# B and C spread from transposed layouts, state rotation in two chunks, an earlier phase table, and a new mixer order

## The edit

The arrays of B and C reach the device with their last two axes exchanged, so that GpSimd writes the block matrices in the layout that TensorE reads (matrix_b, matrix_c); the transposes on TensorE and the copies on ScalarE are gone. The complex factor that went with B is multiplied into C instead (scaled_c). The phase table now covers all eight blocks for 128 tokens, and is used for both chunks of 128 tokens; between the chunks the scanned states are rotated by the eighth stored power, and passed on as the start of the next scan (carry). So a layer makes one table, and layer 1's is made once layer 0's merge is done. The order of taps, rotations, scans, low parts, gate units and sigmoids is new on VectorE, ScalarE and TensorE; the last gate unit follows the GLU product. Declarations and renamed masks are left out of the diff.

```diff
+            def matrix_b(l, half):
+                if l or half:
+                    pool.wait_ge(S_["pe_bu"], l * PER["pe_bu"] + 2 * half)
+                for c in range(2):
+                    o = b_mat[:, c].rearrange("p j (a s) -> p (j a) s", s=S)
+                    pool.tensor_tensor(
+                        o, b_raw[:, c, l, half:half + 1].to_broadcast([P, 8, S]),
+                        feature_mask[:].rearrange("p (g o) -> p g o", o=1).to_broadcast([P, 8, S]),
+                        ALU.mult).then_inc(S_["pool_b"], 1)
+
+            def matrix_c(l, half):
+                if l or half:
+                    pool.wait_ge(S_["pe_y"], l * PER["pe_y"] + half)
+                for c in range(2):
+                    o = c_mat[:, c].rearrange("p j (g h) -> p j g h", g=8)
+                    src = c_bar[:, c, half * HJ:(half + 1) * HJ]
+                    pool.tensor_tensor(
+                        o, src.rearrange("p j (o h) -> p j o h", o=1).to_broadcast([P, HJ, 8, GH]),
+                        state_mask[:, c].rearrange("p (j g o) -> p j g o", g=8, o=1).to_broadcast([P, HJ, 8, GH]),
+                        ALU.mult).then_inc(S_["pool_c"], 1)
+
+            def scaled_c(l):
+                j0 = l * NJ
+                f_re, f_im = (sm[:, k, j0:j0 + NJ].rearrange("p (j o) -> p j o", o=1).to_broadcast([P, NJ, GH])
+                              for k in (10, 11))
+                link(pool.tensor_tensor(c_bar[:, 0], c_raw[:, 0, l], f_re, ALU.mult))
+                link(pool.tensor_tensor(c_tmp[:, 0], c_raw[:, 1, l], f_im, ALU.mult))
+                link(pool.tensor_tensor(c_bar[:, 1], c_raw[:, 1, l], f_re, ALU.mult))
+                link(pool.tensor_tensor(c_tmp[:, 1], c_raw[:, 0, l], f_im, ALU.mult))
+                link(pool.tensor_tensor(c_bar[:, 0], c_bar[:, 0], c_tmp[:, 0], ALU.subtract))
+                link(pool.tensor_tensor(c_bar[:, 1], c_bar[:, 1], c_tmp[:, 1], ALU.add))
+
+            pool.wait_ge(g["mats_in"], 128)
+            matrix_b(0, 0)
...
+                    pool.wait_ge(S_["dve_merge"], l * PER["dve_merge"])
+                    pool.wait_ge(S_["dve_bu"], l * PER["dve_bu"])
...
+                cs, sn = phase[:, 0], phase[:, 1]
+                link(pool.memset(cs[:, :, 0:1], 1.0))
+                link(pool.memset(sn[:, :, 0:1], 0.0))
+                w, n = 1, 0
+                while w < HT:
+                    z_re, z_im = (rot_pow[:, c, n, j0:j0 + NJ].rearrange("p (j o) -> p j o", o=1)
+                                  .to_broadcast([P, NJ, w]) for c in range(2))
+                    tmp = [back_flat[:, a * NJ * w:(a + 1) * NJ * w].rearrange("p (j t) -> p j t", t=w)
+                           for a in range(2)]
+                    link(pool.tensor_tensor(tmp[0], cs[:, :, 0:w], z_re, ALU.mult))
+                    link(pool.tensor_tensor(tmp[1], sn[:, :, 0:w], z_im, ALU.mult))
+                    link(pool.tensor_tensor(cs[:, :, w:2 * w], tmp[0], tmp[1], ALU.subtract))
+                    link(pool.tensor_tensor(tmp[0], cs[:, :, 0:w], z_im, ALU.mult))
+                    link(pool.tensor_tensor(tmp[1], sn[:, :, 0:w], z_re, ALU.mult))
+                    last = pool.tensor_tensor(sn[:, :, w:2 * w], tmp[0], tmp[1], ALU.add)
+                    w, n = 2 * w, n + 1
+                    if w < HT:
+                        link(last)
+                    else:
+                        last.then_inc(S_["pool_phase"], 1)
+                        pool.wait_ge(S_["pool_phase"], (l + 1) * PER["pool_phase"])
+                if l:
+                    matrix_b(l, 0)
+                scaled_c(l)
+                matrix_c(l, 0)
...
                     for q in range(2):
                         pair = 2 * half + q
+                        if pair == 1:
+                            matrix_b(l, 1)
+                        if pair == 2:
+                            matrix_c(l, 1)
                         pool.wait_ge(S_["dve_scan"], l * PER["dve_scan"] + pair + 1)
-                        y_re, y_im = (state[:, c, 2 * q:2 * q + 2] for c in range(2))
-                        c_, s_ = (phase[:, c, 2 * q:2 * q + 2] for c in range(2))
-                        ta, tb = back_tmp[:, 0], back_tmp[:, 1]
+                        y_re, y_im = (chunks(state[:, c, 2 * q:2 * q + 2]) for c in range(2))
+                        c_, s_ = phases(pair)
+                        ta, tb = chunks(back_tmp[:, 0]), chunks(back_tmp[:, 1])
                         link(pool.tensor_tensor(ta, y_im, s_, ALU.mult))
                         link(pool.tensor_tensor(tb, y_re, s_, ALU.mult))
                         link(pool.tensor_tensor(y_re, y_re, c_, ALU.mult))
...
-                high_until(m0 + U_G + 6)
+                gate_sigmoids(l, 2, 3)
+                high_until(m0 + U_G + 5)
                 probs_out(l, 0)
+                gate_sigmoids(l, 3, 4)
+                attention_out(l, 0)
                 gate_sigmoids(l, 4, 5)
-                attention_out(l, 0)
-                mats(l, 1)
+                high_until(m0 + U_G + 7)
                 gate_sigmoids(l, 5, 6)
                 high_until(m0 + U_G + 8)
                 exps(l, 1)
                 gate_sigmoids(l, 6, 7)
+                high_until(m0 + U_G + 9)
                 probs_scaled(l, 1)
-                gate_sigmoids(l, 7, 9)
+                gate_sigmoids(l, 7, 8)
+                high_until(m0 + U_G + 10)
+                probs_out(l, 1)
+                gate_sigmoids(l, 8, 9)
                 high_until(m0 + U_G + 11)
-                probs_out(l, 1)
-                gate_sigmoids(l, 9, 10)
                 attention_out(l, 1)
-                gate_sigmoids(l, 10, 11)
-
                 act.wait_ge(S_["dve_z"], l * PER["dve_z"] + 2)
                 act.activation(ssm_g[:], ssm_z[:], ACT.Gelu_apprx_tanh).then_inc(S_["act_gelu"], 1)
+                gate_sigmoids(l, 9, 11)
                 act.wait_ge(S_["dve_ln"], l * PER["dve_ln"] + 3)
                 act.activation(ln_r[:], ln_r[:], ACT.Sqrt).then_inc(S_["act_ln"], 1)
-                gate_sigmoids(l, 11, 12)
+                act.wait_ge(S_["pe_glu"], l * PER["pe_glu"] + 2)
+                act.activation(ssm_sig[:], halves(5)[:, :], ACT.Sigmoid).then_inc(S_["act_glu"], 1)
                 act.wait_ge(S_["dve_ln"], l * PER["dve_ln"] + 4)
                 for a in range(2):
                     act.activation(conv_sig[:, a], conv_acc[:, a], ACT.Silu, scale=cols[:, l, LG + a:LG + a + 1],
                                    bias=cols[:, l, LB + a:LB + a + 1]).then_inc(S_["act_conv"], 1)
-                act.wait_ge(S_["pe_glu"], l * PER["pe_glu"] + 2)
-                act.activation(ssm_sig[:], halves(5)[:, :], ACT.Sigmoid).then_inc(S_["act_glu"], 1)
+                gate_sigmoids(l, 11, 12)
 
                 for i in range(4):
                     act.wait_ge(S_["dve_merge"], l * PER["dve_merge"] + i + 1)
...
 
                 half, q = pair // 2, pair % 2
-                dve.wait_ge(S_["pool_phase"], l * PER["pool_phase"] + half + 1)
+                dve.wait_ge(S_["pool_phase"], l * PER["pool_phase"] + 1)
                 dve.wait_ge(S_["pe_bu"], l * PER["pe_bu"] + pair + 1)
                 if pair == 2:
                     dve.wait_ge(S_["pe_y"], l * PER["pe_y"] + 1)
-                re, im = halves(4)[:, :], halves(5)[:, :]
-                c_, s_ = (phase[:, c, 2 * q:2 * q + 2] for c in range(2))
+                re, im = chunks(halves(4)), chunks(halves(5))
+                c_, s_ = phases(pair)
...
             def scan(l, pair):
                 q = pair % 2
-                for c in range(2):
-                    for a in range(2):
-                        j = l * NJ + 2 * pair + a
-                        y = state[:, c, 2 * q + a]
-                        step(dve.tensor_tensor_scan(y, sm[:, 3, j:j + 1].to_broadcast([P, T]), y, 0.0,
-                                                    ALU.mult, ALU.add),
-                             S_["dve_scan"] if c and a else g["dve_order"])
+                j = l * NJ + 2 * pair
+                by_re, by_im, carry = (rot_tmp[:, 0, 0, 4 * i:4 * i + 4].rearrange("p (c a) -> p c a", c=2)
+                                       for i in range(3))
+                for chunk in range(2):
+                    if chunk:
+                        last = state[:, :, 2 * q:2 * q + 2, HT - 1]
+                        z_re, z_im = (rot_pow[:, c, 7, j:j + 2].rearrange("p (o a) -> p o a", o=1).to_broadcast([P, 2, 2])
+                                      for c in range(2))
+                        step(dve.tensor_tensor(by_re, last, z_re, ALU.mult))
+                        step(dve.tensor_tensor(by_im, last, z_im, ALU.mult))
+                        step(dve.tensor_tensor(carry[:, 0], by_re[:, 0], by_im[:, 1], ALU.subtract))
+                        step(dve.tensor_tensor(carry[:, 1], by_re[:, 1], by_im[:, 0], ALU.add))
+                    for c in range(2):
+                        for a in range(2):
```

(150 more changed lines are left out.)

11 lines of the change are left out of this document (removed).

## The computation

```python
def s5_ssm(u, a_re, a_im, log_dt, b_re, b_im, c_re, c_im, d_skip, w_glu):
    ...
    lam = lax.complex(a_re, a_im)
    dt = jnp.exp(log_dt)[:, None]
    a_bar = jnp.exp(lam * dt)
    b_bar = ((a_bar - 1.0) / lam)[..., None] * b
    bu = jnp.einsum('blgh,gph->blgp', uf, b_bar)
    ...
    _, xs = lax.associative_scan(combine, (a_seq, bu), axis=1)   # x[t] = a_bar x[t-1] + bu[t]
    y = jnp.real(jnp.einsum('blgp,ghp->blgh', xs, c)) + d_skip * uf
    y = jax.nn.gelu(y.reshape(B, L, SSM_W))
    val, gate = jnp.split(y @ w_glu, 2, axis=-1)
    return val * jax.nn.sigmoid(gate)

for l in range(DEPTH):
    h = rmsnorm(x, g_mix[l])
    q, k, v, fz, u, cz, gz = split(h @ w_in[l] + b_in[l])
    att, ssm, conv = fox_attention(...), s5_ssm(...), conformer_conv(...)
    merged = (gates[:, :, 0] * (att @ w_att_out[l]) + gates[:, :, 1] * (ssm @ w_ssm_out[l])
              + gates[:, :, 2] * (conv @ w_conv_out[l]))
    x = x + merged @ w_o[l]
    x = x + channel_mixer(rmsnorm(x, g_ffn[l]))   # dense in layer 0, experts in layer 1
```

## Where the time went without the edit

| | value |
| --- | --- |
| median of 3 runs | 1722.94 us (1722.46 to 1723.65) |
| profiled execution, its own time | 1724.29 us |
| its span in the trace | 1722.6 us |
| TensorE matmul busy | 1641.1 us, 95% |
| TensorE weight load busy | 1426.6 us, 83% |
| VectorE busy | 1344.6 us, 78% |
| ScalarE busy | 1078.0 us, 63% |
| GpSimd busy | 261.6 us, 15% |
| mean granted TensorE clock | 0.981 of full |
| HBM read | 451.72 MB, 263 GB/s over the span |
| chain that ended last | PE 73%, DVE 13%, POOL 6%, issue 4%, ACT 3%, DMA 1% |

### Profiler output for the unedited kernel

The page is one execution under the profiler, slowest core; times in us unless marked ns, Lnnn a source line. Parts: engine busy times, 40 slices in busy tenths (PEclk is TensorE's granted clock), DMA queues, the critical chain, the costliest instruction groups (busy, mean ns, idle before and its releaser), DMA issues.

```text
span 1722.6 us, 23870 instructions
## 1 busy us (share of the span) xinstructions
PE 1641.1 (95%) x8992; PEld 1426.6 (83%) x8992; DVE 1344.6 (78%) x1139; ACT 1078.0 (63%) x1016; POOL 261.6 (15%) x322
## 2 busy tenths in 40 slices
PE   6987999999999799799999999999999999999997
PEld 6977888999898788588888888888888888888886
DVE  6996466444689656688998988988988988988987
ACT  6754435434576442576776776777777767767775
POOL 2977500000375740000000000000000000000000
PEclk9998999999999899899999999999999999999998
DMA  7532355556454233799999999999999999999993
GB/s 202 159 112 85 103 161 166 181 186 193 151 171 126 95 100 133 267 357 350 359 361 347 366 354 340 358 356 351 357 361 348 353 362 344 358 362 342 364 372 124
DMA packets 236946, 453.77 MB, mean 263 GB/s; under 512 B 13018, under 2 KB 87034, under 8 KB 236874
## 3 DMA queue, kind: packets, MB, share of 16 engines
q1 hardware_dynamic: 235861, 451.51, 75.0%
q0 software_dynamic: 736, 1.21, 0.3%
q10 hardware_dynamic: 277, 0.08, 0.0%
HBM read 451.72 MB, written 1.05 MB: 263 GB/s over the span
## 4 chain that ended last, share of the span: by engine, by line
PE 73%; DVE 13%; POOL 6%; issue 4%; ACT 3%; DMA 1%; SPq 0%; DVEq 0%; ACTq 0%; POOLq 0%
PE bank L1368 22%; PE bank L1370 21%; PE bank L1369 21%; PE bank L1364 6%; DVE conv_acc L1071 2%; DVE raw_lo L910 2%; PE bank L1648 1%; DVE arena L1042 1%; DVE unit_lo L1199 1%; POOL arena L535 1%; ACT unit_hi L822 1%; POOL arena L519 1%; ACT raw_hi L584 1%; POOL arena L515 1%; DMA arena<-in_w_in 1%
## 5 line engine op out<-in xcount | busy, mean ns | idle before, releaser
L1199 DVE TENSOR_TENSOR unit_lo<-arena,unit_hi 128x2048 fp32r<-128x2048 f32 x336 | 764.5, 2290 | 126.8 <-ACT unit_hi L822 126.2
L822 ACT ACTIVATE unit_hi<-arena 128x2048 fp32r<-128x2048 f32 x336 | 644.0, 1920 | 214.2 <-PE bank L1370 214.2
L1368 PE MATMUL bank<-unit_hi,picked_hi 128*128 128x512 f32 x896 | 354.5, 396 | 1.7 <-DVE unit_lo L1199 1.6
L1370 PE MATMUL bank<-unit_hi,picked_lo 128*128 128x512 f32 x896 | 349.6, 390 | 0.0
L1369 PE MATMUL bank<-unit_lo,picked_hi 128*128 128x512 f32 x896 | 349.0, 389 | 0.0
L1368 PE MATMUL bank<-hT_hi,raw_hi 128*128 128x256 f32 x960 | 278.2, 290 | 8.0 <-DVE hT_lo L957 5.8
L1369 PE MATMUL bank<-hT_lo,raw_hi 128*128 128x256 f32 x960 | 273.5, 285 | 0.0
L1370 PE MATMUL bank<-hT_hi,raw_lo 128*128 128x256 f32 x960 | 273.1, 285 | 0.0
L910 DVE TENSOR_TENSOR raw_lo<-arena,raw_hi 128x2048 fp32r<-128x2048 f32 x83 | 199.5, 2409 | 90.6 <-ACT raw_hi L584 89.7
L1368 PEld LDWEIGHTS bank<-unit_hi,picked_hi 128*128 128x128 f32 x896 | 168.3, 188 | 38.2 <-DVE unit_lo L1199 4.6
L1370 PEld LDWEIGHTS bank<-unit_hi,picked_lo 128*128 128x128 f32 x896 | 168.2, 188 | 36.0
(11 more groups left out here) (315 smaller groups left out, 1867.7 us busy)
## 6 DMA issues: line engine op xcount, KB each, us to landing
arena<-in_moe_w_gate SPq DMA_DIRECT2D x112, 1024.0 KB, 7.1
arena<-in_moe_w_up SPq DMA_DIRECT2D x112, 1024.0 KB, 7.1
arena<-in_moe_w_down SPq DMA_DIRECT2D x112, 1024.0 KB, 6.8
arena<-in_w_in SPq DMA_DIRECT2D x42, 1024.0 KB, 5.2
arena<-in_ffn_w_gate SPq DMA_DIRECT2D x11, 1024.0 KB, 5.3
arena<-in_ffn_w_up SPq DMA_DIRECT2D x11, 1024.0 KB, 5.3
arena<-in_ffn_w_down SPq DMA_DIRECT2D x11, 1024.0 KB, 5.1
arena<-in_w_o SPq DMA_DIRECT2D x8, 1024.0 KB, 5.0
```

Source lines behind the costliest of these rows:

```text
L822: act.activation(unit_hi[:, q], unit_raw[:, r], ACT.Copy).then_inc(g["split_hi"], 1)
L1199: dve.tensor_tensor(unit_lo[:, q], unit_raw[:, r], unit_hi[:, q].bitcast(F32), ALU.subtract).then_inc(g["split_lo"], 1)
L1368: pe.matmul(o, lhs_hi, rhs_hi, start=first, stop=False)
L1370: return pe.matmul(o, lhs_lo, rhs_hi, start=False, stop=last)
```

## Measured

Change in run time: -1.0%.

The changed kernel took 1705.67 us (median of 4 runs, 1704.84 to 1706.14) against 1723.3 us for the kernel before in the same comparison: the ratio is 0.9897, with a 95% interval of 0.988 to 0.9914. So it is 17.6 us faster, about half of the 37 us forecast, and just outside the range (1670 to 1704 us).

A forecast was written before the change was run, and what follows sets the result against it. TensorE was taken to bound the kernel at large, but to starve in both mixers during the state-space branch. Idle time 21.6, clock some 8 and transposes 9 us made about 38; 1722.9 - 37 = 1686 us, range 1670 to 1704 us.

The forecast's parts named there:

- smaller gaps: Beside the three starved TensorE stretches in the mixers: may yield some us more, taken to cancel VectorE's added work.
- the transposes, priced at 9 us: TensorE in the mixers: without 64 transposes of at least 0.14 us each it saves another 9 us.
- A table of 31 us on GpSimd: Second phase table in each layer's state-space chain, 130.15 to 161.2 us: some 31 us leave each chain.
- some 30 us in three stretches: TensorE in three 20 us mixer stretches: 21.6 us idle together, plus some 8 us from its lowered clock.
- the gap near 90 us: TensorE busy 12.42 of 20 us, as the first rotation stood behind twelve taps; the new order moves those taps behind it.
- the main risk: Mixers: new orders make engines wait for each other, and layer 0 starts late; about 1730 us, chance of slower 0.03.
- The added scans and small operations of VectorE: Mixers: twice as many half-length scans and four small operations per pair, unpriced, taken to cancel against gains beside the stretches.
- The prediction's own terms (21.6, 7.9 and 9.0 us): TensorE in the mixers: 21.6 us idle time, some 8 us lowered clock, 9 us transposes; about 38 us claimed.

## Looking back

### Why the prediction missed

The main cause of the gain is that the second phase table left the path of the state-space branch. With that table alone left out of the kernel before, it took 1697.5 us instead of 1723.5 us, 26 us less. The main cause of the gain being 17.6 us and not 37 is VectorE's price for it: a table of 128 tokens needs scans in two chunks and a carry, which the prediction set off against smaller gaps, at nothing. With whole scans put back alone, the changed kernel took 1690.83 us instead of 1705.67 us, 14.8 us less. The second cause is the transposes, priced at 9 us and worth 1.7 us.

Point by point:

- *A table of 31 us on GpSimd stands in each layer's chain, and TensorE can give back only what it lost, some 30 us in three stretches.* Right in kind and nearly in size, with two misses that made up for each other. Of those 30 us, 20.5 us (idle time and clock) lay in the two gaps that are the table's, and the kernel without the table gained 26 us, 12.9 us in layer 0 and 13.5 us in layer 1's mixer. The other 9.1 us lay in the gap near 90 us, which is the order's, and the order gave 5.4 us.
- *The gap near 90 us is due to the first rotation standing behind twelve taps, and the new order frees it.* Right: the first scans began at 89.97 instead of 97.35 us. With the old order put back, the changed kernel took 1711.09 us, so the whole new order is worth 5.4 us, and it did not slow the kernel, which the prediction named as the main risk. The scans came 7.4 us sooner, less than the 11.9 us that the twelve taps had taken, since earlier taps took longer: eight taps took 8.34 us from 65.25 us on, and the same eight took 3.28 us from 65.51 us on in the kernel before. GpSimd worked on the large products of its table just then, which stand earlier now; that they are the cause was not tested.
- *64 transposes of at least 0.14 us on TensorE give another 9 us.* Wrong. With transposes and copies left out of the kernel before alone, it took 1721.79 us, 1.7 us less and hardly to be told from none. They stood ahead of waits of TensorE and VectorE, and VectorE's wait for the table grew from 23.2 to 28.2 us instead. The prediction said that some of it would not show where VectorE is full; it was nearly all of it, and it was counted in full. What the transposes are worth once the table's wait is gone was not measured by itself.
- *The added scans and small operations of VectorE cancel against smaller gaps.* This is the step that failed by most. It was left without a price, though it is work on the chain itself. It measured 1.8 us a pair in the trace (4.70 instead of 2.90 us), 14.4 us for eight pairs, and 14.8 us of the kernel's time. That the last two agree so well is in part luck: in the traces 13.3 us lie in the two mixers (6.9 and 6.4 us). The part after the last mixer was 2.4 us shorter (1028.9 instead of 1031.3 us), though it runs the same instructions: a pause of VectorE of 2.29 us ahead of the final norm, with nothing shown to wait for, is there with chunked scans and not with whole ones. Why was not found.

The parts add up: 26 + 1.7 + 5.4 - 14.8 = 18.3 us, and 17.6 us was measured. That they do doesn't show that each would be the same in any order. The prediction's own terms (21.6, 7.9 and 9.0 us) come to 38.5 us, and its sum took 37 without saying why; that is a small part of the miss.

VectorE's work didn't cost by its amount, but by its place. With ten taps of each layer left out behind the last scan, the changed kernel took 1704.99 us, 0.7 us less; with ten left out ahead of the first rotation it took 1701.82 us, 3.9 us less, 3.6 of them in layer 0. The chain of waits had run through the late taps too, but TensorE's gate units, attention and state output reached the next step at nearly the same time (180.22 us, the taps at 180.30 us).

### What to carry to other kernels

When a long step leaves the chain, price in the same breath what the change puts onto the engine that the chain runs through next, at the trace's own cost of one operation: here eight pairs at 1.8 us came to 14.4 us, more than half of the 26 us won. Work taken from an engine ahead of a wait of that engine can be worth almost nothing while the wait itself ends no sooner: here 64 transposes gave 1.7 us. And a line in the chain of waits is worth its length only if no second path ends with it; leaving that work out for one run tells which it is.

### What the runs showed of the hardware

A scan of half the length costs 61% of the whole one. From the lists of one line, duration in ns as min/median/max; first the changed kernel:

```profile
L1055 DVE TENSOR_TENSOR_SCAN arena<-sm,arena x64: 424/483/911, 90.0 to 582.8; 128x128 f32<-128x128 f32 x64
```

and the kernel before:

```profile
L1042 DVE TENSOR_TENSOR_SCAN arena<-sm,arena x32: 691/691/694, 97.3 to 614.1; 128x256 f32<-128x256 f32 x32
```

From 691 to 424 ns, 128 elements fewer save 267 ns, which leaves some 157 ns that don't depend on the length, an estimate from these two lengths; an operation on two or four elements took 0.16 us, much the same. The second chunk's scans, whose start value is read from a tile, took about 0.50 us each and the first's 0.43 us where both ran undisturbed. The Trainium skill, "VectorE: DVE Perf Modes", in the section on the TRN2 errata, says that operations that read SBUF pay a fixed extra latency for each instruction and that many small tiles pay it for each tile; the trace agrees, with the estimate of 157 ns.

GpSimd's operation of one size came at two lengths, by what VectorE ran at the time. The rotation back in the changed kernel, from GpSimd's timeline:

```profile
94.71 3.37 POOL L546 TENSOR_TENSOR arena<-arena 128x512 f32<-128x512 f32 x1 [11.16 <-DVE arena L1055]
98.16 1.29 POOL L547 TENSOR_TENSOR arena<-arena 128x512 f32<-128x512 f32 x1
99.54 1.29 POOL L548 TENSOR_TENSOR arena<-arena 128x512 f32<-128x512 f32 x1
100.91 3.43 POOL L549 TENSOR_TENSOR arena<-arena 128x512 f32<-128x512 f32 x1
```

The two long ones began with VectorE's low parts (2.29 us each, from 94.67 and 100.89 us, two inputs in SBUF), the short ones ran beside reductions of PSUM. A long one ended 1.1 us after the low part beside it (98.08 and 96.96 us). The other way round, four taps beside GpSimd's products took 5.69 us, where ten took 5.00 us with only the end of one such product beside them. The Trainium skill, "SBUF — State Buffer", in the section "Who interferes with whom", says that a VectorE instruction with two SBUF inputs and a GpSimd instruction that reads SBUF contend, and calls the port pair that they share an exclusive lock; the trace agrees, with 3.37 us beside 1.29 us for the same operation.
